# Causal mask of a stick-breaking attention: GpSimd selects in place of TensorE mask matmuls, with four moves in the schedule

### What is the reference?

```python
def one_block(args):                 # 8 heads x 64, 128 queries a block
    z = einsum('bhqd,bhkd->bhqk', q_blk, kh) * scale
    causal = key_pos[None, :] < q_pos[:, None]
    log_fail = where(causal, log_sigmoid(-z), 0.0)
    log_remain = cumsum(log_fail, axis=3, reverse=True) - log_fail
    w = where(causal, exp(log_sigmoid(z) + log_remain), 0.0)
    return einsum('bhqk,bhkd->bhqd', w, vh)

# layer: projections and gates; attention and an S5 state-space branch with
#        gelu and a GLU (y * sigmoid(y @ w_glu + b)); merge, output projection
#        x += norm(...);  x += norm(cross_attention(x, mem))
#        up = causal_conv3(h @ w_up);  x += norm((gelu(gate) * val) @ w_down)
```

### Which lines change?

On diagonal steps a GpSimd select sets the 128x128 block of both heads to zero where the key isn't before the query, once in the exponential (`ez`, before `ln` reads it), once in the weights (`ew`, before `av` reads them); the mask matmuls go. Weight casts of 512-column rows become two transfers, one for each half of the columns. The loads of x are issued one group later. The second branch stage's store of y moves from 19.5 to 21.0 and the store of the GLU output from 8.0 to 6.0 after the last GLU unit; the gelu of the last sub-layer moves from 1.0 to 3.4 after its matmuls, and the GpSimd products from 2.6 to 5.0.

```diff
@@ -68,8 +68,10 @@
         return out
 
 
-def cols512(ap2d):
-    return ap2d.rearrange("r (a c) -> (r a) c", c=512)
+def halves(ap2d):
+
+    n = ap2d.shape[1] // 2
+    return [ap2d[:, 0:n], ap2d[:, n:2 * n]]
 
 
 def attention_steps():
@@ -232,9 +234,9 @@
         if f % 4 == 3 or f == 21:
             L.put(e + 2.2, "ch", t, v, f // 4)
             if v:
-                L.put(e + 1.0, "ge4", t, f // 4)
+                L.put(e + 3.4, "ge4", t, f // 4)
                 for i in range(4 * (f // 4), f + 1):
-                    L.put(e + 2.6 + 0.5 * (i % 4), "am", t, i)
+                    L.put(e + 5.0 + 0.5 * (i % 4), "am", t, i)
     ready = L.at + 2.0
     for h in range(2):
         for tb in range(4):
@@ -272,13 +274,13 @@
             L.put(b + 12.2 + 4.2 * y, "fill", "y", t, hf, y)
             L.put(b + 18.0 + 0.1 * y, "gelu", t, hf, y)
         if hf:
-            L.put(b + 19.5, "yst", t)
+            L.put(b + 21.0, "yst", t)
             for co in range(4):
                 g = b + 18.15 + (step * (1 + co // 2) + 0.15 * co if t < NT - 1 else 9.0 + 3.6 * co)
                 L.put(g, "fill", "glu", t, co)
                 L.put(g + 0.05, "gt", t, co)
                 L.put(g + 3.4 + (1.4 * (co % 2) if t < NT - 1 else -1.4), "gy", t, co)
-            L.put(g + 8.0, "osst", t)
+            L.put(g + 6.0, "osst", t)
     units = L.sorted()
     cut = 1 + [u for w, u in units].index(("fill", "y", 7, 1, 1))
     begin = units[cut - 1][0]
@@ -356,7 +358,7 @@
         if tb == 0:
             first += [("wcv", 0), ("wld", 2), ("wld", 3)]
         first.append(("x", 1, tb))
-    first += [("n1", 1, 0), ("n1x", 1, 0), ("x", 2, 0), ("wcv", 1)]
+    first += [("n1", 1, 0), ("n1x", 1, 0), ("wcv", 1)]
     casts = list(range(N_PIECES))
     setup = list(range(N_SETUP))
     trs = []
@@ -391,8 +393,8 @@
             g = (F + 1) // 4 + 4
             if g < 4 * NT:
                 first.append(("n1x", g // 4, g % 4))
-            if g + 4 < 4 * NT:
-                first.append(("x", (g + 4) // 4, (g + 4) % 4))
+            if g + 3 < 4 * NT:
+                first.append(("x", (g + 3) // 4, (g + 3) % 4))
         if F % 4 == 1:
             g = (F - 1) // 4 + 4
             if g < 4 * NT:
@@ -723,22 +725,22 @@
 
     pieces = []
     for k in ("wk", "wq", "wv", "wo", "w_glu"):
-        pieces.append((k, cols512(wsrc[k]), cols512(wbf[k])))
+        pieces.append((k, halves(wsrc[k]), halves(wbf[k])))
     for h in range(2):
         for c in (4 + h, 6 + h):
-            pieces.append(("w_in_%d" % c, w_in_d[:, 512 * c:512 * c + 512], wbf["w_in"][:, 512 * c:512 * c + 512]))
+            pieces.append(("w_in_%d" % c, [w_in_d[:, 512 * c:512 * c + 512]], [wbf["w_in"][:, 512 * c:512 * c + 512]]))
         if h == 0:
             for k in ("w_ba", "w_bs"):
-                pieces.append((k, cols512(wsrc[k]), cols512(wbf[k])))
-    pieces.append(("w_out", cols512(w_out_d), cols512(wbf["w_out"])))
+                pieces.append((k, halves(wsrc[k]), halves(wbf[k])))
+    pieces.append(("w_out", halves(w_out_d), halves(wbf["w_out"])))
     for p_ in range(4):
         nj = min(3, 11 - 3 * p_)
         a, b = 768 * p_, 768 * p_ + 256 * nj
-        pieces.append(("up_g%d" % p_, up_d[:, a:b], wbf["up"][:, a:b]))
-        pieces.append(("up_v%d" % p_, up_d[:, DFF + a:DFF + b], wbf["up"][:, DFF + a:DFF + b]))
+        pieces.append(("up_g%d" % p_, [up_d[:, a:b]], [wbf["up"][:, a:b]]))
+        pieces.append(("up_v%d" % p_, [up_d[:, DFF + a:DFF + b]], [wbf["up"][:, DFF + a:DFF + b]]))
     for g_ in range(3):
         r0, r1_ = 1024 * g_, min(1024 * (g_ + 1), DFF)
-        pieces.append(("down_%d" % g_, cols512(down_d[r0:r1_, :]), cols512(wbf["down"][r0:r1_, :])))
+        pieces.append(("down_%d" % g_, halves(down_d[r0:r1_, :]), halves(wbf["down"][r0:r1_, :])))
 
     def rows_of(key, k0, k1, c0, c1):
         return wbf[key].rearrange("(kc p) n -> p kc n", p=128)[:, k0:k1, c0:c1]
@@ -1056,15 +1058,12 @@
                 t, p, kb, kbi = STEPS[n]
                 c0, j = first_col(t, kb), (4 * t + p) % 2
                 z = 2 * (n % 2)
-                for w in need("pe", ("kv%d" % j, t, p, 1), ("act_w", n - 2) if n >= 2 else None, ("dve_c", "maskb")):
+                for w in need("pe", ("kv%d" % j, t, p, 1), ("act_w", n - 2) if n >= 2 else None):
                     pe.wait_ge(*w)
                 for hh in range(2):
                     r0 = 64 * hh
                     mm = pe.matmul(ps[z + hh][:, c0:TT], lhsT=Kp[j][r0:r0 + 64, kb * 128:(kb + 1) * 128], rhs=qp[j][r0:r0 + 64, c0:TT],
-                                   start=True, stop=(kb < 4 * t), skip_group_check=True)
-                if kb >= 4 * t:
-                    for hh in range(2):
-                        mm = pe.matmul(ps[z + hh][:, c0:c0 + 128], lhsT=ident_bf[:], rhs=maskb[:], start=False, stop=True, skip_group_check=True)
+                                   start=True, stop=True, skip_group_check=True)
                 mm.then_inc(*up("pe_z", n))
             elif k == "w":
                 n = a[0]
@@ -1084,7 +1083,7 @@
                 t, p, kb, kbi = STEPS[n]
                 c0, j = first_col(t, kb), (4 * t + p) % 2
                 i = 4 * t + p - 1
-                for w in need("pe", ("act_w", n), ("dve_oa", i // 4, i % 4) if kbi == 0 and i >= 0 else None):
+                for w in need("pe", ("pool_mw", n) if kb >= 4 * t else ("act_w", n), ("dve_oa", i // 4, i % 4) if kbi == 0 and i >= 0 else None):
                     pe.wait_ge(*w)
                 for hh in range(2):
                     mm = pe.matmul(ps[4][64 * hh:64 * hh + 64, c0:TT], lhsT=Vp[j][:, kb, 64 * hh:64 * hh + 64], rhs=w_sb[n % 2][:, hh, c0:TT],
@@ -1234,7 +1233,7 @@
                 n = a[0]
                 t, p, kb, kbi = STEPS[n]
                 c0 = first_col(t, kb)
-                for w in need("act", ("act_e", n), ("pe_w", n - 2) if n >= 2 else None, ("dve_R", n - 2) if n >= 2 and STEPS[n - 2][2] else None):
+                for w in need("act", ("pool_me", n) if kb >= 4 * t else ("act_e", n), ("pe_w", n - 2) if n >= 2 else None, ("dve_R", n - 2) if n >= 2 and STEPS[n - 2][2] else None):
                     act.wait_ge(*w)
                 act.activation(out=sp_sb[n % 2][:, :, c0:TT], in_=e_sb[n % 2][:, :, c0:TT], func=AF.Ln, bias=1.0).then_inc(*up("act_sp", n))
             elif k == "ew":
@@ -1789,7 +1788,8 @@
             name, src, dst = pieces[i]
             for w in need("pool", ("cast_" + pieces[i - 2][0],) if i >= 2 else None):
                 pool.wait_ge(*w)
-            pool.dma_start(out=dst, in_=src).then_inc(*dma("cast_" + name))
+            for s_, d_ in zip(src, dst):
+                pool.dma_start(out=d_, in_=s_).then_inc(*dma("cast_" + name))
 
         for u in order:
             k, a = u[0], u[1:]
@@ -1807,6 +1807,14 @@
                 for w in need("pool", ("pool_h", t)):
                     pool.wait_ge(*w)
                 pool.tensor_tensor(out=hc[:, :, 0], in0=hc[:, :, 0], in1=hct[:], op=ALU.add).then_inc(*up("pool_hc", t))
+            elif k in ("ez", "ew") and STEPS[a[0]][2] >= 4 * STEPS[a[0]][0]:
+                n = a[0]
+                t, p, kb, kbi = STEPS[n]
+                c0 = first_col(t, kb)
+                z = (e_sb if k == "ez" else w_sb)[n % 2][:, :, c0:c0 + 128]
+                for w in need("pool", ("act_e", n) if k == "ez" else ("act_w", n)):
+                    pool.wait_ge(*w)
+                pool.affine_select(out=z, in_=z, pattern=[[0, 2], [1, 128]], compare_op=ALU.is_gt, fill=0.0, base=0, channel_multiplier=-1).then_inc(*up("pool_me" if k == "ez" else "pool_mw", n))
             elif k == "am":
                 t, f = a
                 for w in need("pool", ("act_gelu", t, f // 4), ("dve_ffn", "ch", t, 1, f // 4)):
```

### Where does the old version spend its time?

How to read it: one execution, slowest core, us unless ns; L and a number is a source line. 1 busy time by engine, 2 the same in 40 slices (tenths; PEclk the granted TensorE clock), 3 DMA queues, 4 the chain that set the end, 5 groups by cost and what they waited for, 6 DMA issues and landing times.

```text
span 3612.8 us, 54592 instructions; the slowest of 8 cores (3565.9 to 3612.8 us)
## 1 busy us (share of the span) xinstructions
PE 3059.4 (85%) x16243; PEld 1353.2 (37%) x16243; DVE 2258.1 (63%) x4097; ACT 2422.2 (67%) x3308; POOL 251.9 (7%) x257
## 2 busy tenths in 40 slices
PE   5688766568899988998898889988998899888778
PEld 2345444323333333333333333333333333333333
DVE  4473266635784588358836883588368835784586
ACT  4255567668667876787778777877787778766411
POOL 0000000000020002000200020002000200010011
PEclk9799878889999999999999999999999999999899
DMA  9877676648534433443244333432433334233332
GB/s 219 161 181 193 165 125 107 156 122 161 149 105 138 136 94 102 143 137 103 86 139 138 105 109 119 141 106 90 147 118 102 117 114 138 71 92 108 118 107 97
DMA packets 455333, 457.18 MB, mean 127 GB/s; under 512 B 46616, under 2 KB 425128, under 8 KB 451368
## 3 DMA queue, kind: packets, MB, share of 16 engines
q1 hardware_dynamic: 441360, 418.95, 38.6%
q0 software_dynamic: 13520, 34.70, 6.9%
q10 hardware_dynamic: 168, 0.04, 0.0%
HBM read 429.53 MB, written 93.32 MB: 145 GB/s over the span
## 4 chain that ended last, share of the span: by engine, by line
PE 54%; ACT 15%; issue 12%; DMA 9%; DVE 6%; SPq 3%; ACTq 0%; DVEq 0%; POOL 0%; POOLq 0%
PE pp L994 12%; PE pp L1005 8%; PE pp L1077 6%; PE pp L1080 4%; PE pp L941 4%; ACT att_mem L1239 3%; PE pp L1090 3%; PE pp L1063 3%; ACT att_mem L1232 3%; DMA os_s<-work 3%; PE pp L972 2%; PE pp L860 2%; PE pp L950 2%; PE pp L986 1%; ACT work L1334 1%
## 5 line engine op out<-in xcount | busy, mean ns | idle before, releaser
L1232 ACT ACTIVATE att_mem<-pp 128x1024 bf16<-128x1024 f32 (+2 forms) x576 | 548.0, 951 | 568.4 <-PE pp L1063 379.6
L994 PE MATMUL pp<-work 128*128 128x512 bf16 x2816 | 662.5, 387 | 12.5 <-DVE work L1757 10.0
L1247 ACT ACTIVATE att_mem<-pp 128x1024 bf16<-128x1024 f32 (+2 forms) x576 | 548.0, 951 | 74.6 <-PE pp L1080 71.3
L1239 ACT ACTIVATE att_mem<-att_mem 128x1024 bf16<-128x1024 bf16 (+2 forms) x576 | 566.3, 983 | 0.3
L1588 DVE TENSOR_TENSOR att_mem<-att_mem 128x1024 bf16<-128x1024 bf16 (+3 forms) x512 | 343.9, 672 | 305.5 <-ACT att_mem L1239 303.0
L1077 PE MATMUL pp<-att_mem,ntri 128*128 128x512 bf16 (+3 forms) x1152 | 342.5, 380 | 128.5 <-ACT att_mem L1239 109.2
L994 PEld LDWEIGHTS pp<-work 128*128 128x128 bf16 x2816 | 276.6, 100 | 365.0 <-issue 63.2
L1814 POOL TENSOR_TENSOR work<-work 128x512 bf16<-128x512 f32 x176 | 218.2, 1270 | 2449.5 <-ACT work L1334 2070.2
L1090 PE MATMUL pp<-att_mem 128*64 128x512 bf16 (+3 forms) x1152 | 229.9, 393 | 148.6 <-ACT att_mem L1247 143.6
L1747 DVE TENSOR_SCALAR work<-pp,cols 128x512 f32<-128x512 f32 x352 | 283.2, 804 | 91.4 <-PE pp L994 88.3
L1005 PE MATMUL pp<-work 128*128 128x512 bf16 x1408 | 330.7, 389 | 3.5 <-POOL work L1814 3.5
(11 more groups left out here) (252 smaller groups left out, 4030.9 us busy)
## 6 DMA issues: line engine op xcount, KB each, us to landing
work<-up_bf SPq DMA_DIRECT2D x176, 512.0 KB, 5.2
work<-x SPq DMA_DIRECT2D x64, 512.0 KB, 4.5
work<-w_in_bf SPq DMA_DIRECT2D x32, 1024.0 KB, 7.7
work<-down_bf SPq DMA_DIRECT2D x32, 1024.0 KB, 5.4
work<-w_out_bf SPq DMA_DIRECT2D x16, 1024.0 KB, 7.3
work<-xq_bf SPq DMA_DIRECT2D x16, 1024.0 KB, 6.5
work<-xo_bf SPq DMA_DIRECT2D x16, 1024.0 KB, 6.1
out<-work SPq DMA_DIRECT2D x32, 512.0 KB, 5.0
```

The lines of the kernel that those rows point to most:

```text
L994: mm = pe.matmul(o, lhsT=wv[:, kc, (f % 2) * 128:(f % 2 + 1) * 128], rhs=hT[:, kc, :], start=(kc == 0), stop=(kc == 7))
L1232: act.activation(out=e_sb[n % 2][:, :, c0:TT], in_=pz[:, :, c0:TT], func=AF.Exp).then_inc(*up("act_e", n))
L1239: act.activation(out=sp_sb[n % 2][:, :, c0:TT], in_=e_sb[n % 2][:, :, c0:TT], func=AF.Ln, bias=1.0).then_inc(*up("act_sp", n))
L1247: act.activation(out=w_sb[n % 2][:, :, c0:TT], in_=pz[:, :, c0:TT], func=AF.Exp).then_inc(*up("act_w", n))
```

### How long did it take before?

| | before |
|---|---|
| time, median of 3 | 3645.09 us (3643.14 to 3647.55) |
| profiled execution | 3614.33 us, span 3612.8 us |
| TensorE busy | 3059.4 us (85%) |
| VectorE / ScalarE / GpSimd busy | 63% / 67% / 7% |
| TensorE busy, 1000 to 1400 us | 361.28 of 400 us |
| TensorE busy, 640 to 1000 us | 270.43 of 360 us |
| chain that ended last | TensorE 54%, ScalarE 15%, issue 12%, DMA 9%, VectorE 6% |
| of it, store of the GLU output (`DMA os_s<-work`) | 3% |
| exponential to weights (L1247), mean | 951 ns |

### Faster or slower?

New time over old: 1.0076, so slower.

| | before | after |
|---|---|---|
| time, median of 6 | 3644.11 us | 3673.05 us |
| profiled execution | 3614.33 us | 3663.58 us, span 3662.0 us |
| TensorE busy | 3059.4 us (85%) | 3066.1 us (84%) |
| GpSimd busy | 251.9 us (7%) | 385.4 us (11%) |
| mean granted clock, lowest and highest core | 0.943 to 0.952 | 0.936 to 0.944 |

The change makes the kernel slower: ratio 1.0076, 95% interval 1.0048 to 1.0103, some 28 us.

A forecast was written before the change was run, and what follows sets the result against it. From 1000 to 3300 us TensorE (about 90% busy) and the attention loop woven into its dense work set the pace. Terms -18 -25 -10 +10 +8 = -35 us gave 3610 us, range 3575 to 3645 us.

The forecast's parts named there:

- The step that failed: Last sub-layer's gelu, placed behind the VectorE work it waits for, stops blocking ScalarE ahead of a logarithm: 25 of 47.7 us won.
- 10 us won by storing the GLU output sooner: Branch stage, first 1000 us: the GLU output's store, 108 us or 3% of the chain, is issued sooner; 10 us counted.
- 18 us won where TensorE sets the pace: Diagonal steps: 256 mask matmuls removed at 0.1 us each, 26 us in all, about 18 where TensorE sets the pace.
- a loss of 10 us: 256 GpSimd selects, most hidden, but some behind GpSimd's products and a few behind a cast: about 10 us lost.
- a whole step: Diagonal steps: the second select, on the weights, has this long before the value matmul needs it, so most are hidden.
- The prediction's way to the other side: Selects queued behind GpSimd products or a cast hold the logarithm and TensorE: 96 us against a gain of 53, 3680 us.
- 8 us for the first down matmul of each tile: Later GpSimd products may keep each tile's first down projection waiting some 1 us, 8 us lost in all.
- Casts in halves and the loads of x: Weight casts split in two and x loads issued one group later: nothing measurable.

### Why was the prediction wrong?

A gain of 35 us was forecast, 3610 us within 3575 to 3645; the kernel took 3673.05 us where the kernel before took 3644.11, ratio 1.0076 (1.0048 to 1.0103).

- **The main cause is the place of the gelu on ScalarE.** Moved from 1.0 to 3.4 after its matmuls, together with the GpSimd products that need it and with nothing else changed, it makes the kernel 0.49% slower (interval 0.13 to 0.85%), with 37.7 us more in the stages of the up projection of tiles 0 to 5. With the same move, but each gelu issued behind a logarithm instead of ahead of it, the kernel is 1.33% faster than before (0.64 to 2.01%; three executions of 3574 to 3605 us). So neither the move as such nor its lateness costs; what costs is that in each of tiles 0 to 5 the second and the fourth gelu with their two table loads, 1.28 + 1.91 + 1.28 = 4.47 us, now stand between a step's exponentials and its logarithm (before, only the last, small one did). TensorE's next instruction needs that logarithm, and its whole queue, the up matmuls too, stands behind. In the third tile TensorE then stood still for 4.87 us, against 2.26 us before, where the gelu followed a logarithm and used ScalarE's idle 2.15 us. Why the variant is faster even than the kernel before isn't parted: no gelu stands ahead of a logarithm in it, and none waits for VectorE.
- **The step that failed is the one that gave the gelu's move a gain of 25 us.** It said that the gelu, waiting for VectorE, blocks ScalarE ahead of a logarithm, and counted 25 of these 47.7 us of waits (1000 to 3300 us) as won. The waits did go. But of the 23 only two, 1.3 us in all, were those of a gelu that stood ahead of a logarithm; the others stood behind one and ahead of a score exponential. And the step gave the new place no price, as if it were the old one without its wait: the move alone measured 0.49% slower, some 18 us lost instead of 25 won. TensorE's wait for the logarithm rose from 77.5 to 107.1 us on the slowest core from 1000 to 3300 us, and from 108.8 to 143.4 us in the mean of eight cores over the whole span. The order of units was there to be read in the code: before, 8 of the 42 gelus of tiles 0 to 6 precede a logarithm, 6 of them the small last ones; after it is 14, all but two of them in the second and fourth place of tiles 0 to 5; and none in the faster variant.
- **Nearly half of it comes with a lower clock, for which the prediction had no term.** In the up-projection stages of tiles 0 to 5 the mean granted clock was 0.974 before and 0.946 with the gelus and products moved alone. Of the 37.7 us more, 20.3 were idle time of TensorE, and 17.4 passed while it worked on the same matmuls. With each gelu behind a logarithm the clock there was 0.981, and TensorE was idle 9.8 us less than before. At a single spot: behind the stall of 4.87 us the granted clock averaged 0.74 over 5.8 us, and a pair of triangle matmuls took 1.01 us instead of 0.60; behind the 2.26 us stall it was 1.00. From the first triangle matmul after the stall to the value matmul behind the next 16 up matmuls it took 5.88 us instead of 4.40.
- **The table loads.** Each measured 1283 ns. The Trainium skill, page "ScalarE: Activation LUTs", section "What ACT_TABLE_LOAD costs", states about 1283 ns for the load, which this trace confirms, and 2.66 us for a switch with the drain of the engine; here the load starts 0.02 us after the exponential ahead of it ends, and the gelu 1.29 us after the load, so no drain shows. By the page's figure a gelu's two switches would be estimated at 5.3 us; the trace has 2.6 us.
- **The stores of the branch stage.** The prediction counted 10 us won by storing the GLU output sooner. That wait fell, from 37.2 to 13.2 us in the mean of eight cores. But the store of y was moved too, behind other entries of SyncE's queue, and the prediction gave that no price: the GLU matmuls waited 27.1 us for y instead of 8.7. With the two stores moved alone these waits were 13.3 and 29.0 us, and the kernel was 0.38% slower (0.05 to 0.71%), some 14 us lost instead of 10 won.
- **The mask matmuls that go.** The prediction priced 256 of them at 0.1 us each and counted 18 us won where TensorE sets the pace, which was too large. In the trace before, the two of a step start 66 ns apart and the next matmul 56 ns after (medians): 0.12 us a step, 15.6 us for 128 steps, and 9 us for the 76 steps after 1000 us. The Trainium skill, page "TensorE: Matmul & The Clock Gate", section "Wait — 56ns, not 53.3ns?", gives 55.6 ns from start to start for 128 columns at the full clock; the 56 ns agree.
- **The selects.** Right in price: 0.41 us in the median for 128x256 where 0.5 was estimated. The prediction had both mostly hidden, with a loss of 10 us. The one ahead of the logarithm is: ScalarE waited 28.9 us for it in the mean of eight cores. For the one ahead of the value matmul it counted on "a whole step", and there TensorE waited 64.6 us; much of that takes the place of waits for the exponential. With the selects alone the value matmuls' waits grew by 26 us (144.9 to 170.7) and the up-projection stages of tiles 0 to 5 by 15.3 us; with the gelus already moved the selects and the other changes added only 4.7 us there. In time this stays open: with the selects alone a single execution took 3640.61 us, within the spread of the kernel before (3613.87 to 3648.37 us). The prediction's way to the other side had selects hold the logarithm, at 96 us. That didn't come true, though its 3680 us lie near the measured time: TensorE's wait for the logarithm is 109.0 us with the selects alone and 108.8 us before. (By its own terms that way gives 3645 - 53 + 96 = 3688 us, not 3680.)
- **The later GpSimd products.** The prediction took 8 us for the first down matmul of each tile that waits for them. Those waits rose from 3.5 to 7.6 us, so this term was too large; the down stages became shorter, 474.0 to 467.9 us.
- **Casts in halves and the loads of x** were forecast to do nothing measurable. The casts alone measured ratio 1.0007 (0.9976 to 1.0038). The loads of x weren't tried by themselves.

The parts add up within their intervals: gelu 0.49%, all the rest 0.28% (0.04 to 0.53%, measured with the gelu and the products put back), together 0.77% of 0.76%. The two stores alone, at 0.38%, would already fill that rest; how much of it the selects have, these intervals can't tell.

### What carries over to other kernels?

Where a schedule weaves a second chain into an in-order queue, a long instruction isn't placed "later" or "sooner" but between two neighbours: find which of them another engine's queue waits for next, and put the long one behind that, in front of idle time. A wait that vanishes from the profile is worth its time only if the instruction behind it then lands in a gap; write out the new order of each queue before pricing a move. Moving one transfer of an in-order queue also says which transfers it now follows; price these first.

### What did the runs show of the hardware that was not expected?

- A stall of 4.87 us on TensorE was followed by 5.8 us with a mean granted clock of 0.74, so its price was more than its length: TensorE stood still 2.61 us longer than at the same gelu before, and the two groups of eight up matmuls from there on took 4.0 to 5.0 us longer. The length of a stall doesn't settle it: 1.94 + 0.32 us in the kernel before left the clock at 1.00, but in the fast variant, at the same gelu of the same tile, 1.89 + 0.32 us of stall were followed by a pair of matmuls of 1.01 us and a granted clock of 0.71 over 5.9 us. What decides it is not shown:

```profile
1728.14 0.41 PE L1095 MATMUL pp<-att_mem 128*64 128x512 bf16 x2 [1.89 <-ACT att_mem L1252]
...
1729.19 1.01 PE L1082 MATMUL pp<-att_mem,ntri 128*128 128x512 bf16 x2 [0.32 <-ACT att_mem L1244]
```

- The neighbours of 42 gelus, each put 3.4 after its matmuls in both kernels, decide between a ratio to the kernel before of 1.0049 and of 0.9867, nearly 2% of a 3.6 ms kernel, with the same instructions. In the up-projection stages of tiles 0 to 5 the granted clock was 0.946 with the one order and 0.981 with the other.
- On GpSimd a 128x256 bf16 select took 0.41 us in the median but up to 1.86 us, while a 128x128 f32 one took 0.29 us.
